# Order of turn, scores and share in the woven attentions of a two-block transformer kernel

**Profile.** How to read it: one execution, slowest core, us unless ns; L and a number is a source line. 1 busy time by engine, 2 the same in 40 slices (tenths; PEclk the granted TensorE clock), 3 DMA queues, 4 the chain that set the end, 5 groups by cost and what they waited for, 6 DMA issues and landing times.

```text
span 2106.2 us, 33481 instructions
## 1 busy us (share of the span) xinstructions
PE 2091.1 (99%) x13420; PEld 1818.9 (86%) x13420; DVE 1405.5 (67%) x2347; ACT 1058.7 (50%) x1772; POOL 51.9 (2%) x68
## 2 busy tenths in 40 slices
PE   9999999999999999999999999999999999999999
PEld 7888988888998988999988888887777888899997
DVE  4664663467764767688856677757887357678874
ACT  6664545544533543464543565546777234345454
POOL 0000000000000011110100000000000000000000
PEclk9999999999999999999999999999999999999999
DMA  5222522156355366875543522321011233345432
GB/s 192 61 81 61 191 90 80 40 150 190 109 162 153 88 164 171 232 208 156 153 128 112 171 86 81 101 85 52 27 51 36 85 100 94 107 124 158 131 92 79
DMA packets 210828, 243.85 MB, mean 116 GB/s; under 512 B 9953, under 2 KB 193394, under 8 KB 210162
## 3 DMA queue, kind: packets, MB, share of 16 engines
q1 hardware_dynamic: 199410, 208.15, 31.3%
q0 software_dynamic: 11264, 33.56, 7.4%
HBM read 232.77 MB, written 35.65 MB: 127 GB/s over the span
## 4 chain that ended last, share of the span: by engine, by line
PE 95%; DVE 2%; ACT 1%; DMA 1%; issue 1%; SPq 0%; DVEq 0%; ACTq 0%
PE lin L986 19%; PE lin L988 19%; PE lin L987 19%; PE turned L1087 3%; PE score L1561 3%; PE mix L1561 3%; PE score L1562 3%; PE mix L1562 3%; PE mix L1563 3%; PE score L1563 3%; PE mix L1196 2%; PE score L1810 1%; PE score L1182 1%; PE turned L1561 1%; PE turned L1562 1%; PE turned L1563 1%
## 5 line engine op out<-in xcount | busy, mean ns | idle before, releaser
L986 PE MATMUL lin<-xh,wh 128*128 128x512 f32 (+1 forms) x968 | 382.4, 395 | 1.0 <-DVE wl L2852 0.6
L988 PE MATMUL lin<-xh,wl 128*128 128x512 f32 (+1 forms) x968 | 370.0, 382 | 0.0
L987 PE MATMUL lin<-xl,wh 128*128 128x512 f32 (+1 forms) x968 | 368.9, 381 | 0.0
L986 PE MATMUL lin<-ah,wh 128*128 128x512 f32 x724 | 283.5, 392 | 0.2 <-DVE h L2907 0.2
L988 PE MATMUL lin<-ah,wl 128*128 128x512 f32 x724 | 281.1, 388 | 0.0
L987 PE MATMUL lin<-al,wh 128*128 128x512 f32 x724 | 281.0, 388 | 0.0
L2846 DVE TENSOR_TENSOR wl<-raw,wh 128x2048 fp32r<-128x2048 f32 x77 | 176.5, 2292 | 116.2 <-ACT wh L1907 116.2
L986 PEld LDWEIGHTS lin<-xh,wh 128*128 128x128 f32 x968 | 182.2, 188 | 41.4 <-issue 9.2
L988 PEld LDWEIGHTS lin<-xh,wl 128*128 128x128 f32 x968 | 182.0, 188 | 36.4
L987 PEld LDWEIGHTS lin<-xl,wh 128*128 128x128 f32 x968 | 182.5, 189 | 32.4 <-issue 1.0
L1907 ACT ACTIVATE wh<-raw 128x2048 fp32r<-128x2048 f32 x77 | 146.8, 1907 | 94.1 <-PE lin L988 82.6
(11 more groups left out here) (567 smaller groups left out, 4743.6 us busy)
## 6 DMA issues: line engine op xcount, KB each, us to landing
raw<-in_w_in_dram SPq DMA_DIRECT2D x38, 1024.0 KB, 5.3
raw<-in_ffn_w_dram SPq DMA_DIRECT2D x46, 512.0 KB, 4.5
raw<-in_mlp_w_dram SPq DMA_DIRECT2D x20, 1024.0 KB, 5.2
raw<-in_ffn_w_dram SPq DMA_DIRECT2D x20, 1024.0 KB, 5.3
up_sums_ffn<-in_ffn_w_dram POOLq DMA_DIRECT2D x32, 512.0 KB, 5.5
down_sums_ffn<-in_ffn_w_dram POOLq DMA_DIRECT2D x24, 512.0 KB, 5.8
raw<-in_xattn_wkv_dram SPq DMA_DIRECT2D x8, 1024.0 KB, 5.3
raw<-in_w_out_dram SPq DMA_DIRECT2D x8, 1024.0 KB, 5.1
```

What stands on the lines that cost most here:

```text
L986: nc.tensor.matmul(o, w[0], x[0], start=first, stop=False)
L987: nc.tensor.matmul(o, w[0], x[1], start=False, stop=False)
L988: return nc.tensor.matmul(o, w[1], x[0], start=False, stop=last)
```

**Old kernel.**

| what | before |
|---|---|
| median of 3 runs | 2107.25 us (2107.22 to 2108.46) |
| profiled execution, its own time | 2108.07 us |
| span of the profile | 2106.2 us |
| TensorE matmul (PE) busy | 2091.1 us, 99% |
| TensorE weight loads (PEld) busy | 1818.9 us, 86% |
| VectorE (DVE) busy | 1405.5 us, 67% |
| ScalarE (ACT) busy | 1058.7 us, 50% |
| "ns" attention, 1411 to 1627 us: PE busy | 211.72 of 216.00 us |
| the same stretch: DVE, ACT busy | 166.25 us, 150.82 us |
| granted TensorE clock over the span | 0.999 |

**Task.**

```python
def diff_attention(q, k, v, ...):          # "da": 8 heads, 2 score maps each
    s = einsum('bqhcd,bkhcd->bhcqk', q, k) * scale      # causal
    p = softmax(s)
    a = p[:, :, 0] - lam * p[:, :, 1]
    return rmsnorm(einsum('bhqk,bkhe->bqhe', a, v))

def nsa(q, k_cmp, v_cmp, k_slc, ..., gate_logits, ...):   # "ns": 16 heads
    p_cmp = softmax(where(c_valid, q . kc * scale, -1e30))   # few compressed keys
    o_cmp = p_cmp . vc
    o_slc, o_win = two causal softmax attentions             # 512 keys
    g = sigmoid(gate_logits)
    return g0 * o_cmp + g1 * o_slc + g2 * o_win

merged = sigmoid(g_a) * (y_da @ w_proj_da) + sigmoid(g_b) * (y_ns @ w_proj_nsa)
```

**Patch.** On TensorE the turn of page s - 2 moves ahead of the scores of page s. On VectorE a compressed page first takes its scores to SBUF (`take`), then the share of the page before is made, then the mask and maxima. Four of the eight finished head tiles of "ns" (`late`) are read behind ScalarE's copy and VectorE's share instead of ahead of them, and the sigmoid of gate panel 2 is placed in step 38 of "ns", behind the copy.

```diff
+GATE_AT = {38: 2}
@@ tensor: attend
                 for s in range(steps):
+                    j = s - 2
+                    if 0 <= j < n:
+                        pe.wait_ge(at_n, U + j + 1)
+                        if U + j:
+                            pe.wait_ge(at_pt, U + j)
+                        for a, lo, to in pgs[j]["turn"]:
+                            mm = nc.tensor.transpose(pt[a][:, to:to + PART], PB[:, j % 2, a, lo:lo + PART], ident)
+                        mm.then_inc(at_t, 1)
                     if s < n:
...
                         pgs[s]["scores"]()
-                    j = s - 2
-                    if 0 <= j < n:
-                        pe.wait_ge(at_n, U + j + 1)
...
-                        mm.then_inc(at_t, 1)
                     yield
                     mix(s - 2)
                     yield
@@ scalar: attend
-                    for last, *outs in done.get(s, []):
-                        act.wait_ge(at_o, U + last + 1)
-                        for F, dst, pr in outs:
-                            nc.scalar.activation(dst, po[pr][:, :], ACT.Copy).then_inc(fin_hi, 1)
+                    for entry in done.get(s, []):
+                        head_parts(*entry)
...                      # the copy of the turned tile
+                    for entry in late.get(s, []):
+                        head_parts(*entry)
+                    if s in between:
+                        gate_sigmoid(between[s])
@@ scalar: ga_panel
-                for c in range(2):
-                    act.wait_ge(lin_freed[c], freed(p) + 1)
-                nc.scalar.activation(S_sg, S_sg, ACT.Sigmoid).then_inc(mg_sg, 1)
+                if i not in GATE_AT.values():
+                    gate_sigmoid(i)
@@ vector: attend
                 for s in range(steps):
-                    for F, hi, lo, pr in done.get(s, []):
-                        dve.wait_ge(fin_hi, F + 1)
-                        low(lo, po[pr][:, :], hi, fin_read)
+                    for entry in done.get(s, []):
+                        head_low(*entry)
+                    if s < n and "take" in pgs[s]:
+                        pgs[s]["take"]()
+                        share(s - 1)
                     if s < n:
...                      # the tops of page s
+                    if not (s < n and "take" in pgs[s]):
+                        share(s - 1)
+                    for entry in late.get(s, []):
+                        head_low(*entry)
                     yield
@@ vector: cmp_pair (take: the two multiplies that stood in top, with their waits)
-                    if a == 0:
-                        dve.wait_ge(at_s[1], U0["ns"] + it * NG_NS + 1)
-                        dve.wait_ge(at_p[1], U0["ns"] + it * NG_NS)
-                        for b in range(2):
-                            nc.vector.tensor_tensor(SM[:, b, 0:w]..., ps[b][:, 0:w]..., rsc..., ALU.mult).then_inc(cs_r, 1)
@@ ns, on scalar and on vector
-                        done[...] = [...]
+                        (done if pr else late)[...] = [...]
```

More of the change, by code:

```diff
@@ L1976, in token_rows, with attend, head_parts @@
                 op.then_inc(lin_freed[c], 1)
-            def attend(U, pgs, steps, scale=None, done={}):
+            def attend(U, pgs, steps, scale=None, done={}, late={}, between={}):
                 n = len(pgs)
+                def head_parts(last, *outs):
+                    act.wait_ge(at_o, U + last + 1)
+                    for F, dst, pr in outs:
+                        nc.scalar.activation(dst, po[pr][:, :], ACT.Copy).then_inc(fin_hi, 1)
                 for s in range(steps):
-                    for last, *outs in done.get(s, []):
-                        act.wait_ge(at_o, U + last + 1)
-                        for F, dst, pr in outs:
-                            nc.scalar.activation(dst, po[pr][:, :], ACT.Copy).then_inc(fin_hi, 1)
+                    for entry in done.get(s, []):
+                        head_parts(*entry)
                     j = s - 2
@@ L2723, in nq_panel, with gate_sigmoid @@
                 hi(p + 2, 1)
+            def gate_sigmoid(i):
+                for c in range(2):
+                    act.wait_ge(lin_freed[c], freed(P[f"ga{i}"]) + 1)
+                nc.scalar.activation(S_sg, S_sg, ACT.Sigmoid).then_inc(mg_sg, 1)
             def ga_panel(i, parts=2):
@@ L2780, in ns @@
                 parts = {(it - 1) * NG_NS + 8 + 5 * c: (it, c) for it in range(1, 4) for c in range(2)}
-                pgs, done = [], {}
+                pgs, done, late = [], {}, {}
                 for it in range(4):
@@ L2785, in ns @@
                         j = it * NG_NS + 5 + 5 * pr
-                        done[j + 3] = [(j, (F0["ns"] + it * 2 + pr, ah[:, it * 2 + pr, :], pr))]
-                for s, _ in enumerate(attend(U0["ns"], pgs, 4 * NG_NS + 3, float(HALF) ** -0.5, done)):
+                        (done if pr else late)[j + 3] = [(j, (F0["ns"] + it * 2 + pr, ah[:, it * 2 + pr, :], pr))]
+                for s, _ in enumerate(attend(U0["ns"], pgs, 4 * NG_NS + 3, float(HALF) ** -0.5, done, late, GATE_AT)):
                     if s in parts:
@@ L2909, in add, with attend, head_low, share @@
                     nc.vector.scalar_tensor_tensor(hk, pl[c][:, :], scale, hk, ALU.mult, ALU.add).then_inc(lin_freed[c], 1)
-            def attend(U, pgs, steps, done={}):
+            def attend(U, pgs, steps, done={}, late={}):
                 n = len(pgs)
-                for s in range(steps):
-                    for F, hi, lo, pr in done.get(s, []):
-                        dve.wait_ge(fin_hi, F + 1)
-                        low(lo, po[pr][:, :], hi, fin_read)
+                def head_low(F, hi, lo, pr):
+                    dve.wait_ge(fin_hi, F + 1)
+                    low(lo, po[pr][:, :], hi, fin_read)
+                def share(j):
+                    if 0 <= j < n:
+                        for a in range(2):
+                            dve.wait_ge(at_p[a], U + j + 1)
+                        pgs[j]["share"](j, U + j).then_inc(at_n, 1)
+                for s in range(steps):
+                    for entry in done.get(s, []):
[3 more added lines that the diff above has]
+                        share(s - 1)
                     if s < n:
@@ L3939, in cmp_pair, with take @@
                 g, e = it // 2, it % 2
+                w = QT * 2 * CKEY
+                def take():
+                    for b in range(2):
+                        dve.wait_ge(at_s[b], U0["ns"] + it * NG_NS + 1)
+                        dve.wait_ge(at_p[b], U0["ns"] + it * NG_NS)
+                    for b in range(2):
+                        nc.vector.tensor_tensor(SM[:, b, 0:w].rearrange("p (t k) -> p t k", t=QT), ps[b][:, 0:w].rearrange("p (t k) -> p t k", t=QT),
+                                                rsc[:].unsqueeze(2).to_broadcast([PART, QT, 2 * CKEY]), ALU.mult).then_inc(cs_r, 1)
                 def top(s, a):
-                    w, n = QT * 2 * CKEY, it * 2 + a
+                    n = it * 2 + a
                     sm = SM[:, a, 0:w]
@@ L3946, in top @@
                     most = negm[:, 32 + 8 * a:40 + 8 * a]
-                    if a == 0:
-                        dve.wait_ge(at_s[1], U0["ns"] + it * NG_NS + 1)
-                        dve.wait_ge(at_p[1], U0["ns"] + it * NG_NS)
-                        for b in range(2):
-                            nc.vector.tensor_tensor(SM[:, b, 0:w].rearrange("p (t k) -> p t k", t=QT), ps[b][:, 0:w].rearrange("p (t k) -> p t k", t=QT),
-                                                    rsc[:].unsqueeze(2).to_broadcast([PART, QT, 2 * CKEY]), ALU.mult).then_inc(cs_r, 1)
                     dve.wait_ge(cs_r, n + 1)
@@ L3960, in share @@
                 def share(j, u):
-                    w = QT * 2 * CKEY
                     for a in range(2):
@@ L3978, in share @@
                     return op
-                return dict(top=top, share=share)
+                return dict(take=take, top=top, share=share)
             def ns_pair(it, pieces):
@@ L4008, in ns @@
                         k = it * 2 + pr
-                        done[it * NG_NS + 5 + 5 * pr + 3] = [(F0["ns"] + k, ah[:, k, :], al[:, k, :], pr)]
+                        (done if pr else late)[it * NG_NS + 5 + 5 * pr + 3] = [(F0["ns"] + k, ah[:, k, :], al[:, k, :], pr)]
                 parts = {(it - 1) * NG_NS + 9 + 5 * c: (it, c) for it in range(1, 4) for c in range(2)}
-                for s, _ in enumerate(attend(U0["ns"], pgs, 4 * NG_NS + 3, done)):
+                for s, _ in enumerate(attend(U0["ns"], pgs, 4 * NG_NS + 3, done, late)):
                     if s in parts:
```

**Forecast.** The prediction took TensorE, busy 99% of the span, to bound the kernel. Minus 4 to 7 us of gain plus 6 to 14 us of loop gave about plus 5 us: 2112 us, range 2102 to 2121.

**Outcome.** Slower: a run takes 1.1% more time than it did.

| | before | after |
|---|---|---|
| median of four runs | 2107.49 us (2107.22 to 2108.46) | 2130.45 us (2129.70 to 2133.66) |
| ratio | | 1.0111, 95% interval 1.0099 to 1.0124 |
| span of the profile | 2106.2 us | 2127.8 us |
| PE busy | 2091.1 us | 2102.9 us |
| scores of the first causal page of "ns" | at 1412.11 us | at 1415.19 us |

The change makes the kernel slower by 1.1%, 23 us. PE does the same 13420 matmuls. By the positions in the two traces 3.1 us are lost ahead of the last attention and 18.5 us in it; behind it nothing changes. The granted TensorE clock of the profiled execution is 1.0.

The account below looks back on a forecast made before the run.

Parts of the forecast that it names:

- the loop: Last attention: scores, top, share and turn form a loop of about 5.0 us a page, costing 6 to 14 us.
- the sum: Whole kernel: minus 4 to 7 us gained, plus 6 to 14 us lost, about plus 5 us.
- The gain: Last attention: small TensorE waits, mainly the mix's weight loads waiting for ScalarE's copy, go, saving 4 to 7 us.
- the earlier attentions: Attention before the last: its chunks are twice as long, so its time should hardly move.

**Why the prediction missed: the size of the loop was right, and other costs of the new order were put at nothing.**

**Main cause.** TensorE's new order, turn ahead of scores, makes the kernel slower: put alone into the kernel before, it took 2136.66 us against 2107.40. It does so in two main ways: it closes a loop between TensorE and VectorE (8.1 us), and it adds one change of matmul shape at each boundary between dense chunks (7.0 us). The changed kernel took 2130.45 us, forecast were 2112 us with a range of 2102 to 2121. The direction was right, the time outside the range.

**The step that failed is the sum.** It set 6 to 14 us for the loop against a gain of 4 to 7 us, and nothing else. Of the 21.6 us between the two profiles the loop is 8.1, as forecast. The gain came to 3.6 us. The sum had no term for the changes of shape (7.0 us), for what else the dense chunks and mixes of the last attention lose, mostly at the compressed pages (5.4 and 1.6 us), or for the earlier attentions (3.1 us), which it said would hardly move.

**The loop was right.** The prediction said that scores, top, share and turn would form a loop of about 5.0 us a page and cost 6 to 14 us. The changed kernel shows 5.03 us from scores to scores (4.35 before), and with the shares of the last attention cut to 32 columns a piece, which opens the loop, it was 9.7 us faster. The same cut in the kernel before brought 1.6 us. The loop is worth 8.1 us.

**The gain was misread and set too high.** The prediction took 4 to 7 us off because the mix's weight loads waited 12.8 us in 31 places for ScalarE's copy, and the scores would now cover the copy. They did cover it: only 7 such waits are left. But the time from the start of a dense chunk of six matmuls to the mix was 1.57 us before and is 1.59 us now, with the copy done long before, and the mix's weight loads stand idle 19.0 us where it was 16.0. Most of what stood in the profile as a wait for the copy was a gap that the step from 128\*128 to 128\*64 matmuls has in any case. The gain was 3.6 us behind the scores, mostly where a turn had waited for the share of the page next to a compressed one, and more than that was lost again ahead of the mix behind it. The idle time of PE itself, 1.3 us ahead of the mixes and 2.6 us ahead of the turns, together already lay under the 4 to 7 us.

**A change of shape was left out.** At an ordinary boundary of the last attention the old order changed the matmul's shape three times and the new one four times, because the turn no longer stands beside the dense matmuls that share its shape. The turn groups took 42.5 us in place of 35.5, 7.0 us more, and still did so with the loop opened by the short shares. One extra 128\*128 matmul in the kernel before cost 0.26 us between mix and scores and 0.11 us beside the turn, so one more change costs about 0.15 us. Where the mix or the scores beside it were 128\*128 too, it cost 0.06 to 0.11 us. The Trainium skill, in "TensorEngine Tiling (Array Packing)", Key Properties, states that changing the tiling mode drains the engine; the traces agree, with 0.15 to 0.17 us each at the full clock. The attention just ahead has 128\*128 mixes, so there the turn moves from one neighbour of another shape to one of its own, and turn and mix together go only from 1.39 to 1.42 us.

**The pages behind the compressed ones were taken too lightly.** With the order alone in place, the turn waited up to 2.51 us for a share that stood behind six operations on the compressed page. Putting the share first removed that wait, but the compressed page's exponential waited longer on ScalarE, the copy behind it came late, and the mix waited up to 1.77 us. Dense chunks took 3.44, 2.39 and 2.94 us at the three places where 1.55 to 1.57 was usual. The turn of the compressed page itself also waits for its own share, 3.1 us in three places, the first turn of the attention among them. Net, the rest of the change recovers 6 us of the order's 29, about 3 of them a stretch of half clock behind two of the 2.5 us waits. Without the order it is worth nothing (2108.59 us against 2107.40).

**The earlier attentions were said to hardly move.** They lost 3.1 us. By the positions in the traces 1.7 us are lost by 1068 us, nearly all of it in the first attention, before 144 us. Then 1.2 us come back where a wait for converted weights is gone, and 2.5 us are lost in the differential attention, from 1192 us on. There the first turn of each of the four groups of heads, with no scores to fill the time, waits 0.3 us for its share and takes 0.59 us in place of 0.41. The first turn of the last attention, of a compressed page, waits 1.3 us in the same way; that is part of the 5.4 us of its dense chunks.

The sum of the last attention by groups closes: mix 9.7, turn 7.0, dense chunks 5.4, scores minus 3.6, together 18.5 us; with the 3.1 us ahead of it 21.6 us, the difference of the two spans. What was not separated: the causes of the 1.7 us lost first.

**What to carry to other kernels.**

On an engine that is busy nearly all the time, count what a new order puts on the loop between two engines, and bound the gain by the busy engine's own idle rows, not by those of its weight loads. Give neighbours the same matmul shape: each change of it costs about 0.15 us, which some 40 boundaries turn into 7 us here. Moving one operation of an engine ahead of another delays all that waits for the other; follow that chain through the third engine before counting the gain.

**What the runs showed of the hardware.**

- A change of matmul shape between neighbours (128\*128, 128\*64, 64\*128) costs 0.15 to 0.17 us of TensorE at a granted clock of 1.0, and the profile does not show it as idle PE. It appears as "issue" before a weight load, or hides in a wait that has a name: 12.8 us in 31 weight loads of the mix were put down to ScalarE's copy, and with the copy done early 33 of them stood idle 11.9 us for nothing named. In the changed kernel the turns took 7.0 us more in this way.
- PE counted as busy 2102.9 us after and 2091.1 us before for the same matmuls. The count of busy time moved by 11.8 us, so more than half of the 21.6 us lost does not appear as idle time.
- The granted clock fell to 0.5 (1.2 GHz) behind some waits of TensorE and not behind others. With the order alone it fell behind two of three waits of 2.5 us, at 1.5 us of time each; with the old order and the rest of the change it fell once, behind a wait of 2.2 us, at 3.1 us. The profiles of the kernel before, of the changed one and of the other four runs show no such stretch before their last few microseconds. A wait can so cost more than its own length.
- Sigmoid between exponentials costs two table loads of 1.28 us each on ScalarE. The Trainium skill, in "ScalarE activation tables: per-element evaluation and per-set limits", What a function is on this engine, gives 1283 ns for one; the trace agrees.
